# Even mixers of a four-layer diffusion backbone: the interleaved order replaced by a written one

### What does this kernel compute?

```python
def lru_mixer(x_br, gate_br, j, h0_f, h0_b, conv_w, conv_b, lru_wa, lru_ba, lru_wx, lru_bx, lru_lam):
    xc = centred_dwconv(x_br, conv_w[j], conv_b[j]).astype(jnp.float32)      # width 4
    h_f = rg_lru(xc, lru_wa[j, 0], ...)
    h_b = jnp.flip(rg_lru(jnp.flip(xc, 1), lru_wa[j, 1], ...), 1)
    y = ((h_f + h_b) * jax.nn.gelu(gate_br.astype(jnp.float32))).astype(x_br.dtype)
    return y, h_f, h_b

def rg_lru(xc, wa, ba, wx, bx, lam, h0):
    r = sigmoid(heads(xc, wa) + ba)
    i = sigmoid(heads(xc, wx) + bx)
    log_a = -LRU_C * r * softplus(-lam)
    a = exp(log_a)
    u = sqrt(-expm1(2.0 * log_a)) * (i * xc)      # and a[0] * h0 is added to u[0]
    h[t] = a[t] * h[t - 1] + u[t]

# run_trunk, every layer l of 4
    sh1, sc1, g1, sh2, sc2, g2 = ada_mod(cond, w_ada[l], b_ada[l])
    # even: lru_mixer and sgu_mixer of one input projection, then w_out_ab
    # odd: fourier_mixer, then w_out_c
    x = layer_norm(DEEPNORM_ALPHA * x + g1 * mix, ...)
    f = jnp.square(jax.nn.relu(h @ ffn_w1[l])) @ ffn_w2[l]
    x = layer_norm(DEEPNORM_ALPHA * x + g2 * f, ...)
```

### Which lines change?

The generators are replaced by a written order. Scans are functions called one direction after the other, the forward one writes a new buffer HS, and the sum is made in place in HS. The gate branch's matmuls and GeLU stand between the roots and the sum, in banks that are held. The projection is made two pieces ahead, the convolution in two halves. Only the padding of the convolution's input is cleared. In layer 0, two modulation blocks are taken after each of three pieces and the last two in the feed-forward. The deferred normalisation (`flush_deferred`) comes later, and fences leave out DMAs.

```diff
     def refence(b):
         for e_ in ("pe", "act", "dve", "pool"):
-            if P.q[e_]:
-                b.r[e_] = P.q[e_][-1]
+            last = next((o_ for o_ in reversed(P.q[e_]) if not o_.dma), None)
+            if last is not None:
+                b.r[e_] = last
...
+        HS = bigf(o, 1536); o += 1536
...
-        P.add("dve", lambda e: e.memset(XAP.rearrange("p s n -> p (s n)"), 0.0), [], [bXAP])
-        flush_deferred()
+        P.add("dve", lambda e: e.memset(XAP[:, :, 0:2], 0.0), [], [bXAP])
+        P.add("dve", lambda e: e.memset(XAP[:, :, 258:259], 0.0), [bXAP], [bXAP])
...
+        def scan(c4, d_):
+            RA, IG, MU = RAd[d_], IGd[d_], MUd[d_]
...
+            H, bH = (HS, bHS) if d_ == 0 else (IG, bIG)
...
+            TT(MU, MU, IG, ALU.mult, [bMU, bIG], [bMU])
...
-                    [bRA, bMU] + rd, [bIG])
-                yield
+                    [bRA, bMU] + rd, [bH])
...
-        def hsum(c4):
-            TT(MUd[0], IGd[0], IGd[1], ALU.add, [bIGd[0], bIGd[1]], [bMUd[0]])
...
+        def tail_gate(c4):
...
                 ACT(bk[:], bk[:], AF.Gelu_apprx_tanh, [bb], [bb])
-                TT(YAB[:, c4, blk(b)], MUd[0][:, blk(b)], bk[:], ALU.mult, [bMUd[0], bb], [bYAB[c4][b]])
...
+                hold.add(banks.index(bk))
+                tbank[(c4, b)] = (bk, bb)
+
+        def tail_out(c4, b):
+            bk, bb = tbank.pop((c4, b))
+            hold.discard(banks.index(bk))
+            TT(YAB[:, c4, blk(b)], HS[:, blk(b)], bk[:], ALU.mult, [bHS, bb], [bYAB[c4][b]])
+
+        def ada0(n):
+            if l == 0:
+                for _ in range(n):
+                    next(agen0)
+
+        evac(0)
+        conv(0, 0)
+        conv(0, 1)
+        cast(0)
+        evac(1)
+        for d_ in range(2):
+            r_gate(0, d_)
+            decay(0, d_)
+            i_gate(0, d_)
+        conv(1, 0)
+        cap(0)
+        cap(1)
+        conv(1, 1)
+        flush_deferred()
         for c4 in range(4):
-            run_interleaved([gates(c4, 0), gates(c4, 1)])
-            gens = [chain(c4, 0), chain(c4, 1)]
-            if c4 > 0:
-                gens.append(tail(c4 - 1))
+            for d_ in range(2):
+                ACT(MUd[d_], RAd[d_], AF.Square, [bRAd[d_]], [bMUd[d_]])
+            for d_ in range(2):
+                ACT(MUd[d_], MUd[d_], AF.Sqrt, [bMUd[d_]], [bMUd[d_]], scale=-0.25, bias=0.25)
+            for d_ in range(2):
+                STT(IGd[d_], IGd[d_], 1.0, XC2[c4 % 2], ALU.add, ALU.mult, [bIGd[d_], bXC2[c4 % 2]], [bIGd[d_]])
+            scan(c4, 0)
+            tail_gate(c4)
             if c4 < 3:
-                gens.append(prefix(c4 + 1))
-            if l == 0:
-                gens.append(itertools.islice(agen0, 3))
-            run_interleaved(gens)
-            hsum(c4)
+                cast(c4 + 1)
+            if c4 < 2:
+                evac(c4 + 2)
+            if c4 < 3:
+                r_gate(c4 + 1, 0)
+                decay(c4 + 1, 0)
+                i_gate(c4 + 1, 0)
+                r_gate(c4 + 1, 1)
+            scan(c4, 1)
+            if c4 < 3:
+                TT(HS, HS, IGd[1], ALU.add, [bHS, bIGd[1]], [bHS])
+            for b in range(NB):
+                if c4 == 3:
+                    TT(HS[:, blk(b)], HS[:, blk(b)], IGd[1][:, blk(b)], ALU.add, [bHS, bIGd[1]], [bHS])
+                tail_out(c4, b)
+            if c4 < 3:
+                decay(c4 + 1, 1)
+                i_gate(c4 + 1, 1)
+                ada0(2)
+                if c4 < 2:
+                    conv(c4 + 2, 0)
+                cap(0)
+                cap(1)
+                if c4 < 2:
+                    conv(c4 + 2, 1)
             if c4 == 2 and len(slots) < 4:
-                for _ in agen0:
-                    pass
...
-        run_interleaved([tail(3)])
...
         agen = ada_gen(l + 1) if l + 1 < DEPTH else iter(())
+        if l == 0:
+            agen = itertools.chain(agen0, agen)
...
             w1_groups(slv, bs_, fq, range(NB))
             next(agen, None)
+            if l == 0 and fq in (3, 5):
+                next(agen, None)
```

More of the change, by code:

```diff
@@ L286, in fenced @@
         b = Buf(name)
-        for e_ in ("pe", "act", "dve", "pool"):
-            if P.q[e_]:
-                b.r[e_] = P.q[e_][-1]
+        refence(b)
         return b
@@ L664, in even_mixer, with evac @@
         bRAd = [fen("RA0"), fen("RA1")]; bIGd = [fen("IG0"), fen("IG1")]; bMUd = [fen("MU0"), fen("MU1")]
-        bINI = [Buf("INI0"), Buf("INI1")]
-        P.add("dve", lambda e: e.memset(XAP.rearrange("p s n -> p (s n)"), 0.0), [], [bXAP])
-        flush_deferred()
+        bHS = fen("HS")
+        P.add("dve", lambda e: e.memset(XAP[:, :, 0:2], 0.0), [], [bXAP])
+        P.add("dve", lambda e: e.memset(XAP[:, :, 258:259], 0.0), [bXAP], [bXAP])
         def seg(ap):
             return ap.rearrange("p (s n) -> p s n", s=NSEG)
-        stage = {}
-        def prefix(c4):
+        def evac(c4):
             csl = slice(c4 * 128, (c4 + 1) * 128)
-            XC = XC2[c4 % 2]
-            bXC = bXC2[c4 % 2]
-            XCv = seg(XC)
             for b in range(NB):
@@ L685, in prefix, with conv @@
                 ACOPY(XAP[:, 2 * b:2 * b + 2, 2:258], bk[:].rearrange("p (s n) -> p s n", s=2), [bb], [bXAP])
-                yield
-            TS(XAP[:, 1:4, 0:2], XAP[:, 0:3, 256:258], CF[:, 0:1], None, ALU.mult, None, [bXAP, bCF], [bXAP])
-            TS(XAP[:, 0:3, 258:259], XAP[:, 1:4, 2:3], CF[:, 0:1], None, ALU.mult, None, [bXAP, bCF], [bXAP])
-            yield
+        def conv(c4, half):
+            XC, bXC = XC2[c4 % 2], bXC2[c4 % 2]
+            XCv = seg(XC)
             def cw(k):
@@ L694, in prefix, with cast, r_gate @@
             cb = PT[:, R_CONVB + j * 4 + c4:R_CONVB + j * 4 + c4 + 1]
[L695 to L706, removed]
-        rb_store = {}
[L710 to L715, removed]
+            if half == 0:
+                TS(XAP[:, 1:4, 0:2], XAP[:, 0:3, 256:258], CF[:, 0:1], None, ALU.mult, None, [bXAP, bCF], [bXAP])
+                TS(XAP[:, 0:3, 258:259], XAP[:, 1:4, 2:3], CF[:, 0:1], None, ALU.mult, None, [bXAP, bCF], [bXAP])
+                TS(XCv, XAP[:, :, 2:258], cw(2), cb, ALU.mult, ALU.add, [bXAP, bPT], [bXC])
+                STT(XCv, XAP[:, :, 0:256], cw(0), XCv, ALU.mult, ALU.add, [bXAP, bPT, bXC], [bXC])
+            else:
+                STT(XCv, XAP[:, :, 1:257], cw(1), XCv, ALU.mult, ALU.add, [bXAP, bPT, bXC], [bXC])
+                STT(XCv, XAP[:, :, 3:259], cw(3), XCv, ALU.mult, ALU.add, [bXAP, bPT, bXC], [bXC])
+        def cast(c4):
+            ACOPY(XCB, XC2[c4 % 2], [bXC2[c4 % 2]], [bXCB])
+        rb_store = {}
+        def r_gate(c4, d_):
             hb_ = SMALL[:, 96 + (j * 2 + d_) * 4 + c4:96 + (j * 2 + d_) * 4 + c4 + 1]
@@ L718, in gates, with decay, i_gate @@
                 bk, bb = next_bank()
-                MM(bk[:], GWT[:, gd, c4, :], XCB[:, blk(b)], True, True, [bGW, bXCB], [bb])
+                MM(bk[:], GWT[:, d_ * 2, c4, :], XCB[:, blk(b)], True, True, [bGW, bXCB], [bb])
                 hold.add(banks.index(bk))
-                rbanks.append((bk, bb))
+                rb_store[(d_, b)] = (bk, bb)
                 ACT(bk[:], bk[:], AF.Tanh, [bb, bHP], [bb], scale=0.5, bias=hb_)
[L723 to L730, removed]
+        def decay(c4, d_):
             hs_ = SMALL[:, 128 + (j * 2 + d_) * 4 + c4:128 + (j * 2 + d_) * 4 + c4 + 1]
             for b in range(NB):
-                bk, bb = rbanks[b]
-                ACT(RA[:, blk(b)], bk[:], AF.Exp, [bb, bHP], [bRA], scale=hs_, bias=hs_)
+                bk, bb = rb_store.pop((d_, b))
+                ACT(RAd[d_][:, blk(b)], bk[:], AF.Exp, [bb, bHP], [bRAd[d_]], scale=hs_, bias=hs_)
                 hold.discard(banks.index(bk))
[L736 to L739, removed]
+        def i_gate(c4, d_):
             hbi = SMALL[:, 96 + 16 + (j * 2 + d_) * 4 + c4:96 + 16 + (j * 2 + d_) * 4 + c4 + 1]
@@ L742, in chain, with cap @@
                 bk, bb = next_bank()
[L743 to L757, removed]
+                MM(bk[:], GWT[:, d_ * 2 + 1, c4, :], XCB[:, blk(b)], True, True, [bGW, bXCB], [bb])
+                ACT(IGd[d_][:, blk(b)], bk[:], AF.Tanh, [bb, bHP], [bIGd[d_]], scale=0.5, bias=hbi)
+        def cap(d_):
+            TS(RAd[d_], RAd[d_], 1.0, None, ALU.min, None, [bRAd[d_]], [bRAd[d_]])
+        def scan(c4, d_):
+            RA, IG, MU = RAd[d_], IGd[d_], MUd[d_]
+            bRA, bIG, bMU = bRAd[d_], bIGd[d_], bMUd[d_]
+            H, bH = (HS, bHS) if d_ == 0 else (IG, bIG)
+            Hv = seg(H)
             RAv = seg(RA)
             h0c = PT[:, R_H0 + (j * 2 + d_) * 4 + c4:R_H0 + (j * 2 + d_) * 4 + c4 + 1]
+            TT(MU, MU, IG, ALU.mult, [bMU, bIG], [bMU])
             if d_ == 0:
@@ L765, in chain @@
                 P.add("dve", (lambda a__: (lambda e: e.memset(a__, 0.0)))(RAv[:, 4, 255:256]), [], [bRA])
-            yield
             for (t0_, t1_, init, rd) in ((0, 1024, h0c, [bPT]), (1024, 1536, 0.0, [])):
```

(26 more changed lines are left out.)

### Where does the old version spend its time?

How to read it: one execution, slowest core, us unless ns; L and a number is a source line. 1 busy time by engine, 2 the same in 40 slices (tenths; PEclk the granted TensorE clock), 3 DMA queues, 4 the chain that set the end, 5 groups by cost and what they waited for, 6 DMA issues and landing times.

```text
span 2240.9 us, 26869 instructions; the slowest of 8 cores (2220.6 to 2240.9 us)
## 1 busy us (share of the span) xinstructions
PE 1969.5 (88%) x11280; PEld 957.1 (43%) x11280; DVE 1109.0 (49%) x1620; ACT 807.4 (36%) x1234; POOL 175.2 (8%) x218
## 2 busy tenths in 40 slices
PE   1466989999989889999964689999999898999997
PEld 0122544444444444444431244444444444444446
DVE  0578675431155465322477876553224637642126
ACT  1676343320034443310238834433101445332014
POOL 0000220000000310000000004000000022000000
PEclk9787989999999999999987789899999999999999
DMA  9752225554441036455040101364553301332313
GB/s 201 134 94 40 38 38 87 102 102 87 105 121 43 1 63 126 85 103 99 15 85 0 22 19 38 68 121 91 98 105 121 69 13 38 57 55 40 57 19 114
DMA packets 26129, 163.38 MB, mean 73 GB/s; under 512 B 2940, under 2 KB 5524, under 8 KB 9112
## 3 DMA queue, kind: packets, MB, share of 16 engines
q0 software_dynamic: 18432, 131.34, 32.3%
q1 hardware_dynamic: 7576, 30.33, 3.8%
HBM read 286.63 MB, written 6.34 MB: 131 GB/s over the span
## 4 chain that ended last, share of the span: by engine, by line
PE 71%; DVE 13%; issue 7%; DMA 4%; ACT 3%; POOL 0%; SPq 0%; another core or an unknown queue 0%; ACTq 0%; DVEq 0%; POOLq 0%
PE pb L315 69%; DVE XS L333 5%; DVE BIG L348 2%; DMA XS<-xin 2%; ACT BIG L324 2%; DVE BIG L333 1%; DVE BIG L772 1%; DVE XS L348 1%; DMA RING<-ffn_w 1%; PE pb L318 1%; PE pb L321 1%; ACT HB L324 1%; ACT BIG L327 0%; DMA RING<-w_ada 0%; DVE RING L348 0%
## 5 line engine op out<-in xcount | busy, mean ns | idle before, releaser
L315 PE MATMUL pb<-BIG,RING 128*128 128x512 bf16 (+1 forms) x3968 | 866.9, 376 | 18.8 <-DVE XS L333 10.2
L315 PE MATMUL pb<-HB,RING 128*128 128x512 bf16 x3648 | 836.0, 391 | 37.9 <-ACT HB L324 12.5
L315 PEld LDWEIGHTS pb<-HB,RING 128*128 128x128 bf16 x3648 | 362.4, 100 | 488.8 <-issue 60.1
L315 PEld LDWEIGHTS pb<-BIG,RING 128*128 128x128 bf16 x3968 | 382.9, 99 | 439.3 <-issue 16.9
L348 DVE SCALAR_TENSOR_TENSOR BIG<-pb,BIG 128x512 bf16<-128x512 f32 x384 | 265.4, 691 | 350.1 <-ACT BIG L324 336.6
L324 ACT ACTIVATE BIG<-pb 128x512 bf16<-128x512 f32 (+1 forms) x432 | 256.3, 597 | 501.6 <-PE pb L315 454.7
L348 DVE SCALAR_TENSOR_TENSOR XS<-pb,MOD,XS 128x512 f32<-128x512 f32 (+1 forms) x196 | 144.4, 738 | 590.2 <-PE pb L315 590.2
L324 ACT ACTIVATE HB<-XS 128x512 bf16<-128x512 f32 (+1 forms) x196 | 121.7, 621 | 709.6 <-DVE XS L348 709.5
L333 DVE TENSOR_TENSOR XS<-XS,pb 128x1024 f32<-128x1024 f32 (+1 forms) x200 | 232.2, 1173 | 7.1 <-PE pb L321 3.3
L315 PE MATMUL pb<-BIG 128*128 128x512 bf16 (+4 forms) x568 | 128.1, 368 | 114.8 <-ACT BIG L327 97.3
L324 ACT ACTIVATE HB<-XS,B2T,G2T 128x512 bf16<-128x512 f32 x168 | 127.0, 803 | 48.8 <-DVE XS L333 48.8
(11 more groups left out here) (76 smaller groups left out, 823.4 us busy)
## 6 DMA issues: line engine op xcount, KB each, us to landing
RING<-ffn_w POOLq DMA_DIRECT2D x64, 1024.0 KB, 8.6
RING<-w_ada POOLq DMA_DIRECT2D x48, 1024.0 KB, 12.8
RING<-w_in_ab POOLq DMA_DIRECT2D x8, 1024.0 KB, 8.9
BIG<-pd SPq DMA_DIRECT2D x4, 2048.0 KB, 10.0
BIG<-w_out_c SPq DMA_DIRECT2D x4, 2048.0 KB, 8.0
XS<-xin SPq DMA_DIRECT2D x8, 768.0 KB, 52.1
RING<-w_out_ab POOLq DMA_DIRECT2D x4, 1024.0 KB, 8.4
yout<-XS SPq DMA_DIRECT2D x8, 512.0 KB, 2.9
```

The lines of the kernel that those rows point to most:

```text
L315: P.add("pe", lambda e: e.matmul(out, lhsT=lhsT, rhs=rhs, start=start, stop=stop), reads, writes)
```

### How fast was the old version?

| what | value |
|---|---|
| median of three runs | 2248.87 us |
| the profiled execution | 2242.45 us, its span 2240.9 us |
| granted TensorE clock, mean | 0.945 to 0.951 of full speed over the cores |
| TensorE matmuls busy | 1969.5 us, 88% of the span |
| VectorE busy | 1109.0 us, 49% |
| ScalarE busy | 807.4 us, 36% |
| chain of waits: TensorE, VectorE, issue, DMA, ScalarE | 71, 13, 7, 4, 3% |

### What did the forecast say?

VectorE and ScalarE alternating bound the recurrent halves (floor 27 to 28 us a piece), TensorE the rest. Layer 0's 15 us and layer 2's 3, less 2 in the feed-forward, net 16 of 2248.87: 2232 us, 2214 to 2248 8 times in 10.

### What happened to the run time?

The kernel now needs 0.86% less time.

The changed kernel takes 2224.99 us (median of 4 runs) against 2245.76 us for the kernel before on the same chip. Over the undisturbed runs the ratio is 0.9914, with a 95% interval of 0.9885 to 0.9943. So it is faster by 0.6 to 1.2%, about 20 us, and inside 2%. The profiled execution has a span of 2222.0 us on its slowest core.

The account below looks back on a forecast made before the run.

Parts of the forecast that it names:

- VectorE's wait for the GeLU: Recurrent half of the even mixers: the GeLU ahead of the sum removes VectorE's 3.61 us wait.
- ScalarE's 3.16 us wait: Recurrent half: the forward scan's own buffer lets the input gate's tanh run beside the scans, freeing 3.16 us of ScalarE.
- Thirty microseconds a piece: Each piece of 128 channels takes about 30 us in both layers, from 33.6 in layer 0 and 30.3 in layer 2.
- ScalarE's squares wait for both caps: Recurrent half: the new order makes the squares wait for both caps, behind half a convolution; no separate size given.
- the gates for TensorE's slower matmuls: Gate branch and convolution matmuls come ahead of the next root gates, on a TensorE clock of 0.74 to 0.78.
- the 3 in the sum: Layer 2 gains some 3 us: little in its middle, 2 at start and 2 at end, less the deferred normalisation.
- The deferred normalisation moved ahead of the first scan: Layer 2's start: a cost set against its gains, with no separate size given.
- The shorter memset: Start of layer 2's recurrent half: clearing less takes 1.91 us from the start.
- The forecast gain of 15 us: Layer 0's recurrent half: 3.6 us in each of three pieces and about 4 at start and end, some 15 us.
- time for their weights to land: Layer 0: two modulation blocks leave the mixer, the others go two a piece, leaving time for weights; no separate size.
- 2 us for the two blocks: Layer 0's feed-forward takes the two modulation blocks that leave the mixer, 2 us more.
- The strongest way to slower: ScalarE locked behind TensorE's cold matmuls: 34 us a piece, layer 0 gains nothing, 2264 us; slower by over 2% had 0.03.

### Why was the prediction right?

The time came as forecast: 2232 us was said, within 2% of before and most likely faster by 16, and 2224.99 were measured, faster by about 20 (the ratio is 0.9914, interval 0.9885 to 0.9943). The parts of the sum came less well than the whole: layer 2 gave far more than forecast and layer 0 kept less, and that the two errors nearly cancel is luck.

**Main cause, right in kind.** As the prediction said, the change takes out VectorE's wait for the GeLU. Before, VectorE sat 3.61 us in each full piece of layer 2, between the sum of the two directions and the product with the GeLU; the piece took 30.7 us. After, that wait is gone and the piece takes 27.2 us, 3.5 less. With only the GeLU moved behind the next piece's backward exponentials again, VectorE waited 2.76 us there, the piece took 29.9 us, and 11.9 of the 17.8 us gained at the end of the span were lost. So the GeLU's place is about two thirds of the gain, in this order. VectorE is the engine that sets the pace: its work per piece is about 27 us in either kernel, and its work in layer 2's branch is 111 us before and after, in 140 and in 130 us.

**The buffer, wrong.** The prediction gave ScalarE's 3.16 us wait to the forward scan's own buffer. With the buffer alone in the old order the wait was still 3.16 us and the pieces 30.5 and 30.6 us. It is the exponentials that wait, for the scans' reads of the decays; in the changed kernel, with the scans one after the other, they do not. Nor does ending it pay: with scans in step again and no buffer, in the new order, the wait was 3.17 us and the piece 26.6 us. The prediction listed this idle stretch of ScalarE beside VectorE's as a wait that goes; its sum has no term of that size, so the error cost the forecast little.

**Thirty microseconds a piece, too long for layer 2.** The prediction let ScalarE's squares wait for both caps (VectorE's minimum of the decays with 1), and the gates for TensorE's slower matmuls. Both happen: ScalarE waited 0.74 us for a cap in one piece of layer 2 (2.65 in the one before), and the granted clock fell from 0.74 to 0.71. But ScalarE has slack, and no VectorE row of such a piece shows a wait. So layer 2 gained 9.6 us in its recurrent branch, not the 3 in the sum. The deferred normalisation moved ahead of the first scan cost nothing on balance: the first stretch took 59.9 us against 60.1. The shorter memset paid for part of it (ScalarE's wait for it fell from 1.91 to 0.37 us); the rest was not taken apart.

**Layer 0, right and then not.** The forecast gain of 15 us was 14.4 at the last scan. Here the GeLU is the smaller part: with it late, layer 0 still stood 9.1 us ahead at that mark. 5.4 us were gained by the first pair, where the kernel before had taken three modulation blocks and TensorE had waited for the weights of the third:

```profile
95.10 0.99 PE L315 MATMUL pb<-SCB,RING 128*128 128x2 bf16 x32 [4.63 <-DMA RING<-w_ada]
```

That wait is 2.5 to 5.5 us over the eight cores, and the cores with the longer wait gained more by the first pair (4.1 to 4.9 us where it is under 4 us, 5.9 to 7.5 where it is over). It is the wait that the prediction meant when it gave the blocks time for their weights to land. With two blocks ahead of the first pair in the new order that pair still ended 5.3 us ahead, which speaks for this wait and not the blocks' own work as what had cost. But the gain was read only up to the last scan. The loads of the last two projection tiles leave behind the last two modulation blocks, and TensorE waited 8.57 us for them; the stretch to the gating mixer's reciprocal went from 21.1 to 25.6 us, and the gain from 14.4 to 10.5. The prediction missed whose weights stand behind the blocks'. With the blocks and those loads one piece earlier that stretch took 20.2 us, the pieces 27.5 and 28.0 in place of 31.7 and 29.7, and the kernel 2213.91 us, 0.987 of the kernel before.

**The feed-forward, about right.** The prediction set 2 us for the two blocks that moved into layer 0's feed-forward. In the four kernels with them there it took 297.1 to 299.9 us between the median times of its marks, in the four without 294.6 to 295.9, so 1 to 5 us more and 3 on average; the change's own loss is 3.1 us by these marks. Single cores of one kernel differ by up to 7 us there, so that 2 and 3 cannot be told apart.

**The strongest way to slower** was that the written order would lock ScalarE behind TensorE, at 34 us a piece. It did not in this order. Something like it came when only the GeLU was moved into the old order: the next piece's gate matmuls waited for the bank that the last product frees, the pieces took 40 us and the kernel 2319.24. With half of those gates ahead of the products as well, five of six found a bank at once, and the pieces still took 41 us, VectorE waiting 8.27 us for the projection copies behind the gate branch's matmuls. The order that was written holds six banks at a time at most and makes the projection two pieces ahead, and VectorE has neither wait in it. So the GeLU's place is the gain in layer 2, and something in the rest of the order is what makes it affordable. Which part of that rest is needed was not tried.

**How the sum came out.** Layer 2 gave 7 us more than forecast in its branch and some 2 more in its gating mixer, while layer 0 gave back 3.9 and its feed-forward took 1 more than forecast; 4.6 went in the stages between the two even layers, and 3.2 came in those behind layer 2. The cause of these last two was not settled. The 4.6 us are hardly chance alone: the four kernels in the new order lost 2.7 to 4.8 us in those stages, and the three others in the old order from 0.9 us down to a gain of 2.7. The four also share the fences that leave out DMAs, at the head of every feed-forward, and no run undoes that edit. Layer 1's feed-forward, where those fences stand too, took 291.7 to 299.6 us over the cores in the changed kernel and 292.0 to 296.9 before. On the slowest core TensorE waited for its weights once, as the timeline shows:

```profile
833.68 0.94 PE L314 MATMUL pb<-SCB,RING 128*128 128x2 bf16 x32
837.34 7.84 PE L314 MATMUL pb<-HB,RING 128*128 128x512 bf16 x28 [2.71 <-DMA RING<-ffn_w]
```

The 28 matmuls after the wait took 280 ns each on average, where 128 before it took 217. Whether the fences, the new phase of the cores or chance brought such waits is open.

### What carries over to other kernels?

Find the engine whose work fills the piece, and price its waits first: here VectorE's 3.61 us were worth 3.5 us a piece, and ScalarE's 3.16 nothing. When an operand is made earlier, count the banks that are held in the meantime, see which bank the next user is handed, and look at what the earlier matmuls push back: in the old order an early GeLU made the piece 9 to 10 us longer instead of 3.5 shorter, in part by a bank that came late and in part by projection copies that came late. And when small jobs are spread out, look at which transfer stands behind the last of them in the ring: here that was a wait of 8.57 us.

### What did the runs show of the hardware that was not expected?

A VectorE scan that the program makes wait for the scan just before it starts later than one that need not wait. With the scans in step, one scan of 1024 started 2.26 us after the other, which is of the other direction; one direction at a time, the scan of 512 that writes the same buffer started 2.39 us after its scan of 1024. The length of the second scan is not the reason: in the kernel before a scan of 512 started 2.24 us after the other direction's scan of 1024 (1236.56, then 1238.80). The rows, first of the kernel with the scans in step, then of the changed one:

```profile
1254.45 2.35 DVE L751 TENSOR_TENSOR_SCAN BIG<-BIG,PT 128x1024 f32<-128x1024 f32 x1
...
1256.71 2.33 DVE L751 TENSOR_TENSOR_SCAN BIG<-BIG,PT 128x1024 f32<-128x1024 f32 x1
```

```profile
1253.88 2.35 DVE L749 TENSOR_TENSOR_SCAN BIG<-BIG,PT 128x1024 f32<-128x1024 f32 x1
1256.27 1.22 DVE L749 TENSOR_TENSOR_SCAN BIG<-BIG 128x512 f32<-128x512 f32 x1
```

Several such steps in a piece would fit its 26.6 us in step against 27.2 one after the other; the two kernels differ in more, and that difference was not taken apart. The second scan of 512 reads and writes other elements than the first; it waits only because the program orders all writers of one buffer.
